# Head weight tiles split into buffers of their own, and a third mixer with a split forget row

## The diff under test

- The first two weight tiles of each boundary (`head_tile`) are split into their own places `head_hi` and `head_lo`, and no longer into the two slots of `w_hi` and `w_lo`. Their high parts are made ahead of and behind the first `sum_square` of the boundary, and the low part of tile 0 ahead of the residual sums. The low part of tile 1 is made behind `turned_lo(p, 0)` and ahead of the residual rows of the second half, where it stood behind them. The sum of row block 2 (`add_sum`) is made before `normed(1)`, and its square on ScalarE before `turned_hi(p, 0)`.
- Start of the third mixer's units: ScalarE does `take_far(2)` and `take_far(3)`, then the two exponentials, and only then the split of the weight tile behind `s_small`; VectorE's low part of it comes behind the first two `max_scores`. TensorE starts the first filler tile with three of the four `far_ready`.
- Forget row: VectorE writes it as a high part (partitions 0 to 3) and a low part (32 to 35) of a float32r tile `f_two` of 128 partitions, zero elsewhere, and TensorE multiplies it by the float32r `f_pick`.
- End of the third mixer's units: `bank_free` is raised before the last `split_filled`, and only the first two `mg_part` are interleaved with the gates.

```diff
@@ -162,6 +162,7 @@
         gla_norm = cols[:, 138:142]
         cmp_pos = cols[:, 142:174].rearrange("p (x a) -> p x a", x=2)
         b_forget = sb("b_forget", [4, 1])
+        f_pick = sb("f_pick", [P, 4], F32R)
         f_row = sb("f_row", [P, SEQ])
 
         arena = [0]
@@ -249,6 +250,7 @@
         o_rows = place("o_rows", [P, 2, P], Y_ + 46)
         v_ab = place("v_ab", [P, NT, 1024], M_)
         causal_row = place("causal_row", [P, SEQ], W_)
+        f_two = place("f_two", [P, SEQ], W_ + 2, F32R)
         s_prob = place("s_prob", [P, 2, SEQ], E_)
         s_prob_t = place("s_prob_t", [P, 2, SEQ], R_)
         yt_hi = place("yt_hi", [P, 4, SEQ], Y_ + 48, F32R)
@@ -260,6 +262,11 @@
         dist = place("dist", [P, 2, 256], Y_ + 52)
         dist_i = place("dist_i", [P, 256], Y_ + 54, I32)
         bad = place("bad", [P, 3, 256], Y_ + 55)
+        head_at = {1: (Y_ + 8, Y_ + 28, Y_ + 16, Y_ + 36), 2: (Y_, Y_ + 24, Y_ + 16, Y_ + 40),
+                   3: (Y_, Y_ + 8, Y_ + 16, E_), 4: (Y_, Y_ + 24, Y_ + 16, Y_ + 40),
+                   5: (Y_ + 8, Y_ + 28, Y_ + 16, Y_ + 36)}
+        head_hi, head_lo = [{(p, i): place(f"head_{kind}{p}{i}", [P, TILE], at[2 * i + (kind == "lo")], F32R)
+                             for p, at in head_at.items() for i in range(2)} for kind in ("hi", "lo")]
         ps = ctx.enter_context(nc.psum_tensor("ps", [P, 8, 512], F32))
         ps_flat = ps[:, :, :].rearrange("p b c -> p (b c)")
 
@@ -321,6 +328,10 @@
 
             return t[:, s, :].rearrange("p (k c) -> p k c", k=8)
 
+        def head_by8(t, p, i):
+
+            return t[p, i][:, :].rearrange("p (k c) -> p k c", k=8)
+
         def by2(t, s):
 
             return t[:, s, :].rearrange("p (k c) -> p k c", k=2)
@@ -781,18 +792,22 @@
                     act.wait_ge(h_ready, h_before + t + 1)
                     square_m(t, e + (2 * (t // 2) + 2 if partial is not None else 0) + t, h[:, t, :], m[:, t, :]).then_inc(squares, 1)
 
+                def head_split_hi(i):
+                    act.wait_ge(w_loaded[(n + i) % 2], loaded(n + i))
+                    nc.scalar.activation(head_hi[p, i][:, :], w_raw[:, (n + i) % 2, :], ACT.Copy).then_inc(w_hi_ready, 1)
+
+                act.wait_ge(mm_done, st.done + st.count - 2)
+                if p == 5:
+                    act.wait_ge(mg_ready, DK)
+                head_split_hi(0)
                 sum_square(0)
+                head_split_hi(1)
                 sum_square(1)
                 h_square(0)
                 h_square(1)
-                split_hi(n, n % 2, loaded(n), st.done + st.count + 1)
-                if not partial:
-                    sum_square(2)
+                sum_square(2)
                 turned_hi(p, 0)
-                if partial:
-                    sum_square(2)
                 sum_square(3)
-                split_hi(n + 1, (n + 1) % 2, loaded(n + 1), st.done + st.count + 3)
                 h_square(2)
                 h_square(3)
                 turned_hi(p, 1)
@@ -1217,13 +1232,13 @@
                     n = filler.tile(j) + 2
                     split_hi(n, n % 2, loaded(n), filler.done(j))
 
+            take_far(2)
+            take_far(3)
+            exp_scores(0)
+            act.wait_ge(far_turned, 4)
+            exp_scores(1)
             n = S["s_small"].first + 1
             split_hi(n, n % 2, loaded(n), S["s_va"].done + 6)
-            take_far(2)
-            exp_scores(0)
-            take_far(3)
-            act.wait_ge(far_turned, 4)
-            exp_scores(1)
             for u in range(N_S):
                 for j in filler.finished(u):
                     take_filled(j)
@@ -1326,6 +1341,13 @@
                                                            hi.bitcast(F32), ALU.mult, ALU.subtract)
                     o.then_inc(x_ready, 1)
 
+            def head_split_lo(p, i):
+
+                n = S[HEADS[p]].first + i
+                dve.wait_ge(w_hi_ready, n + 1)
+                nc.vector.tensor_tensor(head_lo[p, i][:, :], w_raw[:, n % 2, :], head_hi[p, i][:, :].bitcast(F32),
+                                        ALU.subtract).then_inc(w_lo_ready, 1)
+
             def split_counted(n):
 
                 dve.wait_ge(w_lo_ready, n)
@@ -1353,6 +1375,7 @@
                     nc.vector.scalar_tensor_tensor(h[:, t, :], m[:, t, :], rstd[:, q % 16:q % 16 + 1], h[:, t, :],
                                                    ALU.mult, ALU.add).then_inc(h_ready, 1)
 
+                head_split_lo(p, 0)
                 for t in (0, 1):
                     if partial:
                         add_sum(pass_no, t)
@@ -1362,19 +1385,18 @@
                 gained(1)
                 joined(1)
                 normed(0, e + 2)
+                if partial:
+                    add_sum(pass_no, 2)
                 normed(1, e + 3)
-                split_counted(n)
                 turned_lo(p, 0)
-                for t in (2, 3):
-                    if partial:
-                        add_sum(pass_no, t)
+                head_split_lo(p, 1)
+                if partial:
+                    add_sum(pass_no, 3)
                 for t in (2, 3):
                     gained(t)
-                for t in (2, 3):
                     joined(t)
                 normed(2, e + 6)
                 normed(3, e + 7)
-                split_counted(n + 1)
                 turned_lo(p, 1)
 
             def add_sum(pass_no, t):
@@ -1752,8 +1774,6 @@
                 split_next(S["s_qk"], i, i % 2)
             for i in range(3):
                 split_next(S["s_va"], i, i % 2)
-            n = S["s_small"].first + 1
-            split_lo(n, n % 2)
 
             def stat(u):
                 return att_stat[:, u % 2, 8 * (u // 2 % 2):8 * (u // 2 % 2) + 8]
@@ -1804,8 +1824,12 @@
                 fa, fb = f_row[0:4, :], f_tmp[0:4, :]
                 chain.link(nc.vector.tensor_scalar(fa, fa, 0.0, None, ALU.min))
                 chain.link(nc.vector.tensor_tensor(fb, fb, fa, ALU.subtract))
-                nc.vector.tensor_tensor_scan(fa, ones[0:4, 0:1].broadcast_to([4, SEQ]), fb, 0.0,
-                                             ALU.mult, ALU.add).then_inc(f_made, 1)
+                chain.link(nc.vector.tensor_tensor_scan(fa, ones[0:4, 0:1].broadcast_to([4, SEQ]), fb, 0.0,
+                                                        ALU.mult, ALU.add))
+                nc.vector.tensor_tensor(f_pick[:, :], ident[:, 0:4], ident[:, 32:36], ALU.add)
+                chain.link(nc.vector.tensor_scalar(f_two[:, :], causal_row[:, :], 0.0, None, ALU.mult))
+                chain.link(nc.vector.tensor_copy(f_two[0:4, :], fa))
+                nc.vector.tensor_tensor(f_two[32:36, :], fa, f_two[0:4, :].bitcast(F32), ALU.subtract).then_inc(f_made, 1)
 
             def split_filled(phase):
                 for j in filler.finished(phase):
@@ -1822,6 +1846,8 @@
 
             max_scores(0)
             max_scores(1)
+            n = S["s_small"].first + 1
+            split_lo(n, n % 2)
             for u in range(N_S):
                 if u + 2 < N_S:
                     max_scores(u + 2)
@@ -1836,9 +1862,10 @@
             take_up(N_S + 1)
             take_pair(N_S // 2 - 1)
             take_up(N_S + 2)
-            split_filled(N_S + 2)
+            dve.wait_ge(upa_gated, DK)
             dve.wait_ge(bank_free, 4 + S["s_upa"].unit)
             dve.sem_inc(bank_free, DK)
+            split_filled(N_S + 2)
 
             st = S["s_upb"]
 
@@ -1850,12 +1877,12 @@
                 dve.wait_ge(mm_done, st.done + f + 1)
                 nc.vector.scalar_tensor_tensor(gate_of(DK + f), gate_of(DK + f), 1.0,
                                                ps[:, (st.unit + f) % 4, :], ALU.add, ALU.mult).then_inc(bank_free, 1)
-                if f >= 2:
+                if f in (2, 3):
                     mg_part(f - 2)
-            mg_part(DK - 2)
-            mg_part(DK - 1)
+            for f in range(2, DK):
+                mg_part(f)
             splits_halved("s_out")
-            n = S["g_up0"].first
+            head_split_lo(5, 0)
             for a in range(2):
                 for t in (2 * a, 2 * a + 1):
                     dve.wait_ge(mm_done, sum_done(8, t))
@@ -1863,8 +1890,9 @@
                     nc.vector.tensor_tensor(h[:, t, :], h[:, t, :], m[:, t, :], ALU.add).then_inc(h_ready, 1)
                 normed(2 * a, 36 + 2 * a)
                 normed(2 * a + 1, 36 + 2 * a + 1)
-                split_counted(n + a)
                 turned_lo(5, a)
+                if a == 0:
+                    head_split_lo(5, 1)
 
             def swiglu_pair(st, part, it, ahead):
                 for q in range(2):
@@ -1940,7 +1968,7 @@
             def head_tile(p, st, i, a, first, between=None):
 
                 n, toks, base = st.first + i, slice(256 * a, 256 * a + 256), x_base(p, a)
-                hi, lo = by8(w_hi, n % 2), by8(w_lo, n % 2)
+                hi, lo = head_by8(head_hi, p, i), head_by8(head_lo, p, i)
```

(5 more changed lines are left out.)

## The computation

```python
SEQ, D_MODEL = 512, 1024                       # one sequence, float32

def first_block(x, ...):                       # two layers
    h = x
    for layer in range(2):
        xn = _rms_norm(h, norm_g[layer, 0])
        m = _even_mixer(xn, ...) if layer % 2 == 0 else _sgu_mixer(xn, ...)
        h = h + _rms_norm(m, norm_g[layer, 1])
        f = _squared_relu_mlp(_rms_norm(h, norm_g[layer, 2]), ffn_w1[layer], ffn_w2[layer])
        h = h + _rms_norm(f, norm_g[layer, 3])
    return h

def second_block(x, c, ...):                   # one layer
    mod = silu(c) @ w_ada + b_ada
    sh1, sc1, g1, sh2, sc2, g2 = split(mod, 6)
    h = rms_norm(x, norm_mix) * (1 + sc1) + sh1
    x = x + g1 * token_mixer(h, ...)           # the third mixer
    h = rms_norm(x, norm_ffn) * (1 + sc2) + sh2
    x = x + g2 * swiglu(h, w_ffn_in, w_ffn_out)
    return rms_norm(x, norm_final)

def token_mixer(h, w_in, b_forget, w_up_a, w_up_b, w_out):
    qa, ka, va, qb, kb, vb, fz, gza, gzb = split(h @ w_in, ...)
    ya = dilated_mixture(qa, ka, va) @ w_up_a            # 12 heads of 64, strides 1, 4, 16
    yb = forgetting_attention(qb, kb, vb, fz, b_forget) @ w_up_b
    return (sigmoid(gza) * ya + sigmoid(gzb) * yb) @ w_out

def forgetting_attention(q, k, v, f_logit, b_forget):    # 4 heads of 64
    F = cumsum(log_sigmoid(f_logit + b_forget), axis=1)
    s = q @ k.T / 8 + (F[query] - F[key])                # causal, then softmax, then @ v
```

## Where the time went without the edit

| | before |
|---|---|
| median of 3 runs | 2136.08 us (2135.97 to 2136.76) |
| the profiled execution: its own time, its span | 2136.94 us, 2135.1 us |
| TensorE matmuls busy | 2095.5 us (98%) |
| VectorE, ScalarE, GpSimd busy | 992.5 us (46%), 686.1 us (32%), 397.1 us (19%) |
| TensorE share of the chain that ended last | 91%; VectorE 4%, ScalarE 2% |
| TensorE waits at boundary 2 / 4 / 5 | 4.4 us / 4.6 us / 2.0 us |
| TensorE waits at the start / end of the third mixer's units | 4.9 us / 2.9 us |
| granted clock from 1468 to 1471 us, from 1360 to 1364 us | 0.55, 0.50 |

### One profiled run, no edit

How to read it: one execution, slowest core, us unless ns; L and a number is a source line. 1 busy time by engine, 2 the same in 40 slices (tenths; PEclk the granted TensorE clock), 3 DMA queues, 4 the chain that set the end, 5 groups by cost and what they waited for, 6 DMA issues and landing times.

```text
span 2135.1 us, 27673 instructions
## 1 busy us (share of the span) xinstructions
PE 2095.5 (98%) x11290; PEld 1708.9 (80%) x11290; DVE 992.5 (46%) x1344; ACT 686.1 (32%) x962; POOL 397.1 (19%) x286
## 2 busy tenths in 40 slices
PE   9999999999999999999999999999999999999998
PEld 7876688888878998888888878886877788888886
DVE  5347758437254436616725333722432554332335
ACT  6356643222123323314222221524333233212211
POOL 2000017839801101001782000200000210000000
PEclk9999999999999999999999999999999999999999
DMA  6210025534522232232552232122121223322321
GB/s 220 80 60 21 21 89 159 185 117 154 182 81 89 82 107 79 80 108 80 168 187 90 97 99 99 60 89 79 44 72 45 79 79 99 108 91 87 98 99 59
DMA packets 138985, 209.46 MB, mean 98 GB/s; under 512 B 5306, under 2 KB 114040, under 8 KB 138872
## 3 DMA queue, kind: packets, MB, share of 16 engines
q1 hardware_dynamic: 129904, 180.89, 26.2%
q0 software_dynamic: 6912, 25.17, 3.6%
q10 hardware_dynamic: 2056, 1.76, 0.3%
HBM read 205.70 MB, written 2.10 MB: 97 GB/s over the span
## 4 chain that ended last, share of the span: by engine, by line
PE 91%; DVE 4%; ACT 2%; POOL 1%; issue 1%; POOLq 0%; ACTq 0%; DVEq 0%
PE ps L1918 27%; PE ps L1920 26%; PE ps L1919 26%; DVE w_lo L1281 1%; PE ps L2312 1%; PE ps L2301 1%; PE ps L2324 1%; PE ps L1973 1%; PE ps L2432 1%; PE ps L2526 1%; PE ps L2503 1%; PE ps L2504 1%; DVE h L1353 0%; POOL rstd L591 0%; PE ps L2094 0%
## 5 line engine op out<-in xcount | busy, mean ns | idle before, releaser
L1281 DVE TENSOR_TENSOR w_lo<-w_raw,w_hi 128x2048 fp32r<-128x2048 f32 x161 | 374.1, 2324 | 581.4 <-ACT w_hi L697 581.3
L1918 PE MATMUL ps<-x_hi,w_hi 128*128 128x512 f32 (+1 forms) x1408 | 547.8, 389 | 7.2 <-ACT v_ab L1166 3.9
L1920 PE MATMUL ps<-x_hi,w_lo 128*128 128x512 f32 (+1 forms) x1408 | 538.3, 382 | 0.0
L1919 PE MATMUL ps<-x_lo,w_hi 128*128 128x512 f32 (+1 forms) x1408 | 537.9, 382 | 0.0
L697 ACT ACTIVATE w_hi<-w_raw 128x2048 fp32r<-128x2048 f32 x162 | 309.7, 1912 | 524.0 <-PE ps L1920 414.4
L1918 PEld LDWEIGHTS ps<-x_hi,w_hi 128*128 128x128 f32 x1408 | 266.2, 189 | 75.1 <-issue 16.2
L1920 PEld LDWEIGHTS ps<-x_hi,w_lo 128*128 128x128 f32 x1408 | 265.2, 188 | 55.9
L1919 PEld LDWEIGHTS ps<-x_lo,w_hi 128*128 128x128 f32 x1408 | 265.5, 189 | 52.0 <-issue 0.5
L1918 PE MATMUL ps<-w_hi,h_hi 128*128 128x512 f32 x688 | 272.6, 396 | 1.3 <-DVE col_bias L1644 1.3
L1919 PE MATMUL ps<-w_lo,h_hi 128*128 128x512 f32 x688 | 272.2, 396 | 0.0
L1920 PE MATMUL ps<-w_hi,h_lo 128*128 128x512 f32 x688 | 272.1, 396 | 0.0
(11 more groups left out here) (348 smaller groups left out, 2513.7 us busy)
## 6 DMA issues: line engine op xcount, KB each, us to landing
w_raw<-in_ffn_w SPq DMA_DIRECT2D x64, 1024.0 KB, 5.4
ada_w<-in_w_ada POOLq DMA_DIRECT2D x48, 512.0 KB, 4.2
w_raw<-in_w_ffn_in SPq DMA_DIRECT2D x22, 1024.0 KB, 5.1
w_raw<-in_w_in SPq DMA_DIRECT2D x20, 1024.0 KB, 5.3
w_raw<-in_o_w_in SPq DMA_DIRECT2D x16, 1024.0 KB, 5.7
w_raw<-in_w_ffn_out SPq DMA_DIRECT2D x11, 1024.0 KB, 4.9
w_raw<-in_e_w_in SPq DMA_DIRECT2D x9, 1024.0 KB, 5.2
w_raw<-in_o_w_out SPq DMA_DIRECT2D x8, 1024.0 KB, 4.9
```

What stands on the lines that cost most here:

```text
L1281: nc.vector.tensor_tensor(w_lo[:, slot, :], w_raw[:, slot, :], w_hi[:, slot, :].bitcast(F32), ALU.subtract).then_inc(w_lo_ready, 1)
L1918: nc.tensor.matmul(dst, a_hi, b_hi, start=start, stop=False)
L1919: nc.tensor.matmul(dst, a_hi, b_lo, start=False, stop=False)
L1920: return nc.tensor.matmul(dst, a_lo, b_hi, start=False, stop=stop_)
```

## A guess before measuring

The prediction took TensorE, 98% busy, to bound the kernel. Forget row 6, start of the mixer's units 3, their end 1.6 and boundaries 3 made about 13.5 us: 2122.5 us, range 2115 to 2130 us.

## Timing with the edit

New time over old: 0.9982, so close to no change.

The kernel after takes 2133.8 us (median of 20 runs, 2131.77 to 2139.38), the kernel before in the same sitting 2138.7 us (20 runs, 2135.75 to 2145.86). The ratio is 0.9982, with an interval of 0.9974 to 0.9990: about 4 us faster, where 13.6 us had been forecast.

A forecast was written before the change was run, and what follows sets the result against it.

The forecast's parts named there:

- the third mixer's order: Start and end of the third mixer's units: net 3 us at the start and 1.6 us at the end.
- The forget row: Attention units using the forget row: sixteen float32r matmuls instead of 32 matmul records take some 6 us less on TensorE.
- Start of the third mixer's units: There the 3.9 us take_far wait and the 0.55 clock go, a wait of about 2 us comes; net 3 us.
- a new wait of 2 us on the next weight tile: After the first filler unit TensorE meets about 2 us, as the tile behind s_small is split after two exponentials.
- End of the units: End of the third mixer's units: the 2.4 us wait on the bank release falls to under 1 us, 1.6 us won.
- Boundaries: 1 to 2 us won at boundaries 2 and 4 each, nothing at 1 and 3, up to 1 us at 5; 3 us.
- The forecast's own counter-case: All five boundaries: split delays transposes 2.3 us, clock falls; up to 18 us lost against 10.6 us, about 2143 us; slower 0.03.
- its largest term: The forget row: some 6 us less of TensorE's matmul time.

## Review

### Why the time fell by 4 us and not by 13.6

The forecast was 2122.5 us, 13.6 us faster; measured were 2133.8 us against 2138.7 us, ratio 0.9982 (0.9974 to 0.9990). **The missing gain has two causes of like size. The low part of each boundary's second weight tile, put in front of the residual rows of the second half, holds TensorE's transposes back; and the 16 bytes per partition of the new tile `f_pick` move every buffer allocated behind it by 32 bytes in SBUF, which slows the matmuls.** With that one split put back behind the rows, still into its own buffer, the kernel took 2127.15 us, ratio 0.9938 (0.9921 to 0.9955) to before, 9 us faster than after. The line that reserves `f_pick`, alone in the kernel before and never used, made it 0.30% slower (0.18% to 0.42%), about 6.4 us: 512-column matmuls that stream `x_hi` or `x_lo` start 234.2 ns apart instead of 232.7 ns, and there are about 3560 of them (5.3 us).

Against the forecast: the boundaries lost 3.8 us in the profiled execution, where 3 us were to be won (6.8 us); the shift had no term (6.4 us); the forget row and the third mixer's order won 1.9 and 1.6 us more than forecast. That is the 9.7 us between 13.6 and 3.9.

The waits hardly show the shift (with it alone they are 1.7 us longer in all): TensorE is "busy" in either case. Thirty-two unused bytes more in the kernel after brought the ratio to before from 0.9982 to 0.9896, 18 us. This is a third place for the buffers and not that of before: the kernel after with its buffers where they had been was not run, so what the shift costs inside it is taken from the kernel before.

Point by point:

- *The forget row, 16 float32r matmuls for 32 records of float32, saves 6 us.* The gain was right and somewhat more. One price was not: the matmul of 512 columns was put at 0.39 us and its record reads 0.50 us. The records of the widest to the narrowest form keep TensorE busy for 6.7 us instead of 12.8 us, and the units that use them are 7.9 us shorter, in after and with this part alone. Yet alone it is worth only a ratio of 0.9989 (0.9979 to 0.9999), 2 us, since its own tile brings the shift. The step counted the instruction and not the memory that it asked for.
- *Start of the third mixer's units: the 3.9 us wait and the halved clock behind it go, a new wait of 2 us on the next weight tile comes, net 3 us.* The old wait and the halved clock went as forecast, the new wait did not come. The trace of after wins 4.9 us there. With the mixer's order alone the split ends 4.4 us behind the copy that frees TensorE (1474.3 and 1469.9 us), and TensorE had work without a wait until its low part was there. The clock at this place is not safe: in the two kernels made from after, with the split behind and with 32 bytes more, it fell to 0.71 and 0.66 in a stretch of 4 us some microseconds later, with no wait over 1.0 us near it.
- *End of the units, 1.6 us.* Right: the wait fell from 2.4 to 1.0 us, and 1.3 us are won from the last unit to boundary 5. The reordering of the mixer alone measured 0.9962 (0.9950 to 0.9975), 8 us, in its trace 6.9 us.
- *Boundaries: 3 us won (1 to 2 us at boundaries 2 and 4 each, up to 1 us at 5); the split in front of the second half's rows costs no more than what is taken out ahead of it.* This step failed in its sign: the trace of after shows 3.8 us lost over five boundaries (+0.7, -0.3, +0.7, +0.3 and +2.4 us in their order); with the boundaries' change alone in the kernel before the ratio was 1.0001 (0.9989 to 1.0012), nothing won. The forecast took VectorE's work for a chain in which only the sum of the pieces counts. But the two splits had been standing where VectorE had to wait anyway. The first one filled the wait for the transposes of the first half: at boundary 4 the time from the first residual join to the first `x_lo` is 9.93 us with the split in it (1338.69 to 1348.62 us before) and 9.93 us without it (1349.69 to 1359.62 us after), where the sum of a row block (1.2 us) had moved in and VectorE still idled for 1.7 us at its end. The second one filled the wait for the transposes of the second half. In front of the rows it moves them: at boundary 5 the time from the first `x_lo` to the end of the last `m` is 13.8 us before, 16.0 us in after and 13.8 us with the split put back. At boundary 4 it is 17.8, 18.0 and 15.8 us: there the moved sum and the new order of the rows win 2.0 us, and the split takes 2.2 us. With the split alone put back the five boundaries showed 4.6 us won instead of 3.8 us lost, so the forecast's 3 us were there to be had without this one move.
- *Part of that price can be TensorE's clock.* In after the transposes wait up to 4.3 us for `m`, and the granted clock is 0.57 (boundary 2), 0.50 (boundary 4) and 0.70 (boundary 5) of full speed in stretches of 4 us: half speed, 1.2 of 2.4 GHz, for part or all of each. With the split behind the rows no wait is longer than 2.1 us and the clock reads 1.00 in all three places. The one place where the clock's share can be told apart is boundary 2: the same instructions won 1.7 us there in an execution with full clock and 0.3 us in after. The Trainium skill's page "TensorE: Matmul & The Clock Gate", section "What's actually happening", describes these two states; the trace agrees with them.

The sum of the parts, taken from the trace of after but for the shift, which is timed: the mixer's order -6.2 us (4.9 and 1.3), the forget row -7.9 us, the boundaries +3.8 us, the shift +6.4 us. That is -3.9 us, and the ratio says -3.9 us (0.0018 of 2138.7). So exact a meeting is luck, since a row of one trace is good to a microsecond or two. The parts timed alone do not add up so well: the mixer's order 8.1 us faster, the forget row with its shift 2.3 us faster, the boundaries 0.2 us slower, some 10 us faster in all, where the whole is 3.9 us faster. Each of these times is good to 2 or 3 us; why the whole is some 6 us slower than they say stays open.

The forecast's own counter-case named the split in front of the rows and the clock, but gave it 18 us at five boundaries and would have it decide the sign; it was real and about half that size. What the forecast gave no room to is a change of speed of all matmuls: 0.30% of 2140 us is 6.4 us, as much as its largest term.

### What to carry to other kernels

In a kernel that one engine bounds at 98%, compare the distance between the starts of the same instructions in stretches that a change does not touch, before its waits are counted: a busy share hides a matmul that got 0.6% slower (234.2 ns for 232.7 ns), and here a new small tile ahead of the large buffers was enough for that. Small tiles can be allocated behind the large ones, so that these keep their start (not run here); and more than one start is worth a try, since the first was not the best here. Before a piece of work is moved off a chain, look at whether the engine would wait there anyway: such a piece is free where it stands, and put ahead of a chain it costs nearly its full length (2.2 of 2.3 us here), and the clock besides where it falls in the wait.

### What the runs showed of the hardware

TensorE's rate depends on where its SBUF operands start. With `w_hi` and `w_lo` at 0 modulo 128 bytes, 512-column float32r matmuls that stream `x_hi`/`x_lo` start 232.7, 234.2 and 233.3 ns apart with those buffers at 0, 32 and 64 modulo 128; those that stream the weights against `h2_hi`/`h2_lo` start 232.9, 233.4 and 229.6 ns apart. All three kernels without `f_pick` have the first rate and all four with it alone ahead of the buffers the second. Those that stream weights gained most from the third place, at 256 columns too (120.6 to 118.5 ns): the two groups do not rank the three places alike. Whether the start itself counts, or its distance from the weights' buffers, and whether it is the streamed or the held operand, was not tried.

The Trainium skill's page "SBUF — State Buffer", section "Operand start alignment", asks that an operand start at a multiple of its element size and says "This is about legality, not speed"; all placements here keep that rule, and the ratio still went from 0.9982 to 0.9896 between two of them.

A float32r matmul of 128 columns by all 128 partitions took 327 ns in its record, against two records of 320 ns for the plain float32 one of 4 partitions; at 512 columns it was 501 ns against two of 639 ns.
